# A last norm by row: weighted rows turned inside the last output projection, scaled in place behind it

**Profile.** The page is one execution under the profiler, slowest core; times in us unless marked ns, Lnnn a source line. Parts: engine busy times, 40 slices in busy tenths (PEclk is TensorE's granted clock), DMA queues, the critical chain, the costliest instruction groups (busy, mean ns, idle before and its releaser), DMA issues.

```text
span 3596.9 us, 49257 instructions
## 1 busy us (share of the span) xinstructions
PE 3335.9 (93%) x18887; PEld 2691.6 (75%) x18887; DVE 2303.0 (64%) x3840; ACT 1495.9 (42%) x2609; POOL 945.6 (26%) x487
## 2 busy tenths in 40 slices
PE   5998899799999999999969999988999999999997
PEld 3776688677887777888757777876779777788876
DVE  6887888763556765555557757896536554556564
ACT  4665365333344124322456655653334421342233
POOL 1003243211132224222510043432111521422242
PEclk9999999899999999999979999998999999999999
DMA  4434455444743522111221123544449211221112
GB/s 169 130 110 136 118 151 142 121 110 127 280 152 103 159 84 82 49 36 36 82 106 57 50 71 86 158 129 122 115 125 337 77 53 53 65 72 36 36 52 90
DMA packets 569015, 383.83 MB, mean 107 GB/s; under 512 B 67802, under 2 KB 522445, under 8 KB 568781
## 3 DMA queue, kind: packets, MB, share of 16 engines
q1 hardware_dynamic: 568781, 380.68, 35.2%
HBM read 299.01 MB, written 80.54 MB: 106 GB/s over the span
## 4 chain that ended last, share of the span: by engine, by line
PE 71%; DVE 16%; DMA 4%; issue 4%; ACT 4%; SPq 1%; POOL 1%; DVEq 0%; ACTq 0%; POOLq 0%
PE bank L230 55%; DVE dnp_conv L1767 3%; DVE dnp_diag_term L1845 2%; DVE h_lo L684 1%; PE bank L2289 1%; DMA dn_planes<-dnp_inv_t 1%; DVE dnp_diag_inv L1848 1%; DVE res_ada_sums L279 1%; PE bank L2492 1%; DVE res_h L672 1%; PE bank L2519 1%; PE bank L1457 1%; PE bank L2533 1%; POOL w_lo L212 1%; PE bank L2065 1%
## 5 line engine op out<-in xcount | busy, mean ns | idle before, releaser
L230 PE MATMUL bank<-h_hi,w_hi 128*128 128x512 f32 x3616 | 1478.1, 409 | 52.6 <-DVE h_lo L126 16.0
L230 PE MATMUL bank<-h_lo,w_hi 128*128 128x512 f32 x3616 | 1427.2, 395 | 0.0
L230 PE MATMUL bank<-h_hi,w_lo 128*128 128x512 f32 x3616 | 1427.0, 395 | 0.0
L212 POOL TENSOR_TENSOR w_lo<-w_raw,w_hi 128x1024 fp32r<-128x1024 f32 x262 | 653.1, 2494 | 1424.9 <-ACT w_hi L203 1424.9
L230 PEld LDWEIGHTS bank<-h_hi,w_hi 128*128 128x128 f32 x3616 | 691.2, 191 | 232.4 <-issue 60.5
L230 PEld LDWEIGHTS bank<-h_lo,w_hi 128*128 128x128 f32 x3616 | 692.3, 191 | 149.4 <-issue 13.2
L230 PEld LDWEIGHTS bank<-h_hi,w_lo 128*128 128x128 f32 x3616 | 689.9, 191 | 150.3
L1767 DVE SCALAR_TENSOR_TENSOR dnp_conv<-dnp_raw,dn_conv_w,dnp_conv 128x512 f32<-128x512 f32 x288 | 263.6, 915 | 243.1 <-ACT dnp_conv L1589 235.8
L203 ACT ACTIVATE w_hi<-w_raw 128x1024 fp32r<-128x1024 f32 x292 | 306.0, 1048 | 81.9 <-DMA w_raw<-in_pool_w_in 24.9
L721 DVE SCALAR_TENSOR_TENSOR x_res<-bank,mod_gate,x_res 128x512 f32<-128x512 f32 x128 | 95.9, 750 | 262.3 <-PE bank L230 261.3
L783 ACT ACTIVATE res_sq<-x_res 128x512 f32<-128x512 f32 x160 | 101.1, 632 | 316.9 <-DVE x_res L721 313.7
(11 more groups left out here) (314 smaller groups left out, 4483.5 us busy)
## 6 DMA issues: line engine op xcount, KB each, us to landing
dnr_in<-dn_planes SPq DMA_DIRECT2D x112, 512.0 KB, 6.9
dn_planes<-y SPq DMA_DIRECT2D x192, 256.0 KB, 2.5
w_raw<-in_dn_w_in SPq DMA_DIRECT2D x64, 512.0 KB, 4.4
w_raw<-in_swa_w_in SPq DMA_DIRECT2D x36, 512.0 KB, 3.6
w_raw<-in_rg_w_in SPq DMA_DIRECT2D x32, 512.0 KB, 5.0
w_raw<-in_rg_w_out SPq DMA_DIRECT2D x32, 512.0 KB, 3.9
w_raw<-in_dn_w_out SPq DMA_DIRECT2D x32, 512.0 KB, 4.0
w_raw<-in_pool_w_in SPq DMA_DIRECT2D x32, 512.0 KB, 4.4
```

Of the source, the lines that this page charges most:

```text
L212: alu.tensor_tensor(self.lo[j % SLOTS][:, :, :], self.raw[j % 2][:, :, :], self.hi[j % SLOTS][:, :, :].bitcast(F32), ALU.subtract).then_in ...
L230: ins = self.nc.tensor.matmul(out, w[slot][:, k, :], x[:, k, cols], start=(k == 0 and n == 0), stop=(k == KT - 1 and n == 2))
```

**Starting point.**

| what | value |
|---|---|
| time, median of 3 runs | 3600.72 us (3597.53 to 3604.08) |
| span of the profiled execution | 3596.9 us |
| PE busy | 3335.9 us, 93% |
| DVE busy | 2303.0 us, 64% |
| ACT busy | 1495.9 us, 42% |
| POOL busy | 945.6 us, 26% |
| share of PE in the chain that ended last | 71% |

**Reference program.**

```python
def rms_norm(x, w):
    xf = x.astype(jnp.float32)
    y = xf * lax.rsqrt(jnp.mean(xf * xf, axis=-1, keepdims=True) + EPS)
    return (y * w.astype(jnp.float32)).astype(x.dtype)

def reference(x, c, ...):
    for layer in range(DEPTH):          # DEPTH = 4
        h = rms_norm(x, norm_w[layer]) * (1.0 + scale) + shift
        y = ...                         # the layer's mixer, ending in  @ w_out
        x = x + gate * y
    return rms_norm(x, final_norm_w)
```

**Patch.** In the last layer's phase, ScalarE multiplies each tile of x by its final weights in place, right after squaring it. One step later TensorE turns that tile's four 128 x 128 blocks, between two multiplications, and VectorE (even steps) or ScalarE (odd steps) copies them into a stage that holds the whole chunk as rows. The sum over the partitions is made by four matmuls with the squares as the stationary operand and one column of ones, so that each row's sum is a column entry on the partition of that row. ScalarE takes the root, VectorE the reciprocal, and both scale the staged rows in place, 128 rows of 1,024 at a time, before SyncE stores them. Chunk 0's rows are scaled and stored while chunk 1 is multiplied. The second buffer of squares, the buffers of the other norms and the matching loops behind the projection are gone in this phase.

```diff
@@ -511,6 +511,8 @@
 
 
 NHF = 4
+ROWS = CH // P
+TURN_LAG = 1
 RING, SUMS = (0, 4), (5, 7)
 
 
@@ -530,18 +532,24 @@
     if not final:
         core.norms += 1
     with ExitStack() as ctx:
-        sq = [core.sb(f"{tag}_sq{i}", [P, CH], F32, ctx) for i in range(2)]
+        sq = [core.sb(f"{tag}_sq{i}", [P, CH], F32, ctx) for i in range(1 if final else 2)]
         total = [core.sb(f"{tag}_sq_total{i}", [P, CH], F32, ctx) for i in range(NCH)]
-        rstd = core.sb(f"{tag}_rstd", [P, CH], F32, ctx)
-        logv = core.sb(f"{tag}_log", [P, CH], F32, ctx)
-        hf = [core.sb(f"{tag}_h{i}", [P, CH], F32, ctx) for i in range(NHF)]
+        if not final:
+            rstd = core.sb(f"{tag}_rstd", [P, CH], F32, ctx)
+            logv = core.sb(f"{tag}_log", [P, CH], F32, ctx)
+            hf = [core.sb(f"{tag}_h{i}", [P, CH], F32, ctx) for i in range(NHF)]
         s_xt = core.sem(f"{tag}_x_transposed")
         if final:
-            stage = [core.sb(f"{tag}_stage{i}", [P, D], F32, ctx) for i in range(2)]
-            s_norm = core.sem(f"{tag}_normalized")
-            s_tout = core.sem(f"{tag}_out_transposed")
+            stage = [core.sb(f"{tag}_stage{c}", [P, ROWS, D], F32, ctx) for c in range(NCH)]
+            row_rms = core.sb(f"{tag}_row_rms", [P, NCH, ROWS], F32, ctx)
+            row_scale = core.sb(f"{tag}_row_scale", [P, NCH, ROWS], F32, ctx)
...
@@ -577,8 +585,16 @@
                     sp.wait_ge(core.table_copied, 1)
                     sp.dma_start(core.swa_table, core.table_in.unsqueeze(1).broadcast_to([HQ, QW, REL]))\
                         .then_inc(core.table_stored, 16)
+            def store_rows(c):
+                for t in range(ROWS):
+                    sp.wait_ge(s_stage[t % 2], 2 * c + t // 2 + 1)
+                    at = half * HALF + c * CH + t * P
+                    sp.dma_start(A["out"][0, at:at + P, :], stage[c][:, t, :]).then_inc(s_out, 16)
+
             for j in range(0 if ingest else len(steps)):
                 w.load_to(sp, tile0 + j + 3)
+                if final and j == KT + 5:
+                    store_rows(0)
                 if split_ab and j == 5:
                     core.fence(sp)
                     sp.dma_start(wab[:, :, :], A["dn_w_in"][0].rearrange("(t p) n -> p t n", p=P)[:, :, 4 * D:4 * D + 16])\
@@ -595,13 +611,8 @@
                 load_x(core, A, sp, half + 1)
             core.clear_last(sp)
             if final:
-                for t in range(HALF // P):
-                    for i in range(2):
-                        sp.wait_ge(s_stage[i], t + 1)
-                    at = half * HALF + t * P
-                    sp.dma_start(A["out"][0, at:at + P, :], stage[t % 2][:, :]).then_inc(s_out[t % 2], 16)
-                for i in range(2):
-                    sp.wait_ge(s_out[i], 16 * (HALF // P // 2))
+                store_rows(NCH - 1)
+                sp.wait_ge(s_out, 16 * NCH * ROWS)
             core.leave_sp(sp, cleared=True)
 
         @block.tensor
@@ -612,8 +623,24 @@
 
             def sum_squares(c):
                 pe.wait_ge(s_add, KT * c + KT)
+                if final:
+                    for t in range(ROWS):
+                        ins = nc.tensor.matmul(core.bank[SUMS[c]][:, t:t + 1], total[c][:, t * P:t * P + P],
+                                               core.ones[:, 0:1], start=True, stop=True)
+                    ins.then_inc(s_sum, 1)
+                    return
                 nc.tensor.matmul(core.bank[SUMS[c]][:, :], core.ones[:, :], total[c][:, :], start=True, stop=True)\
                     .then_inc(s_sum, 1)
+
+            def turn_x(j):
+                c, d = steps[j]
+                pe.wait_ge(s_xw, j + 1)
+                if j >= 2:
+                    pe.wait_ge(s_rows[j % 2], j // 2)
+                for t in range(ROWS):
+                    ins = nc.tensor.transpose(core.bank[2 + j % 2][:, t * P:t * P + P],
+                                              x[:, d, c * CH + t * P:c * CH + t * P + P], core.ident[:, :])
+                ins.then_inc(s_tout, 1)
 
             for j, (c, d) in enumerate(steps):
                 if j >= 2:
@@ -631,8 +658,13 @@
                                each_k=core.y_is_split(c) if d == 0 else None)
                 if d == 0 and c:
                     sum_squares(c - 1)
+                if final and j > TURN_LAG - 1:
+                    turn_x(j - TURN_LAG)
                 if late and j >= 6 and j % 2 == 0:
                     late.reduce(pe, (j - 6) // 2)
+            if final:
+                for j in range(len(steps) - TURN_LAG, len(steps)):
+                    turn_x(j)
             if final or ada:
                 sum_squares(NCH - 1)
             else:
@@ -642,18 +674,6 @@
             if ada:
                 for t in range(len(ada.blocks)):
                     ada.reduce(pe, t)
-            if final:
-                for t in range(HALF // P):
-                    c = t // 4
-                    for g in range(2):
-                        n = 2 * t + g
-                        pe.wait_ge(s_norm, 8 * c + 4 * g + 4)
-                        if t:
-                            pe.wait_ge(s_stage[g], t)
-                        for k in range(4):
-                            ins = nc.tensor.transpose(core.bank[2 + n % 2][:, k * P:k * P + P],
-                                                      x[:, 4 * g + k, t * P:t * P + P], core.ident[:, :])
-                        ins.then_inc(s_tout, 1)
             pe.wait_ge(s_x, len(steps) - 1)
             core.leave(pe, "pe")
 
@@ -662,10 +682,6 @@
             m = c * KT + k
             if k == 0:
                 dve.wait_ge(s_r, c + 1)
-            if final:
-                nc.vector.scalar_tensor_tensor(x[:, k, cs[c]], x[:, k, cs[c]], core.final_w[:, k:k + 1],
-                                               rstd[:, :], op0=ALU.mult, op1=ALU.mult).then_inc(s_norm, 1)
-                return
             if m >= NHF:
                 dve.wait_ge(core.h_split[m % 2], split0 + (m - NHF) // 2 + 1)
             col = (layer + 1) * KT + k
@@ -696,6 +710,11 @@
             nc.scalar.activation(h_hi[:, k, cs[c]], hf[m % NHF][:, :], ACT.Identity,
                                  bias=core.modB[:, col:col + 1]).then_inc(s_hi, 1)
 
+        def rows_of(j):
+
+            c, d = steps[j]
+            return stage[c][:, :, d * P:d * P + P], core.bank[2 + j % 2][:, :].rearrange("p (t k) -> p t k", t=ROWS)
+
         @block.vector
         def _(dve):
             core.enter(dve)
@@ -705,9 +724,26 @@
                 dve.wait_ge(s_sq, j + 1)
                 if d:
                     dve.wait_ge(s_add, j)
-                    nc.vector.tensor_tensor(total[c][:, :], total[c][:, :], sq[j % 2][:, :], ALU.add).then_inc(s_add, 1)
+                    nc.vector.tensor_tensor(total[c][:, :], total[c][:, :], sq[j % len(sq)][:, :], ALU.add).then_inc(s_add, 1)
                 else:
-                    nc.vector.tensor_copy(total[c][:, :], sq[j % 2][:, :]).then_inc(s_add, 1)
+                    nc.vector.tensor_copy(total[c][:, :], sq[j % len(sq)][:, :]).then_inc(s_add, 1)
+
+            def take_rows(j):
+
+                if j % 2 == 0:
+                    dve.wait_ge(s_tout, j + 1)
+                    nc.vector.tensor_copy(*rows_of(j)).then_inc(s_rows[0], 1)
+
+            def scale_rows(c):
+
+                dve.wait_ge(s_rms, c + 1)
+                nc.vector.reciprocal(row_scale[:, c, :], row_rms[:, c, :]).then_inc(s_rs, 1)
+                dve.wait_ge(s_rs, c + 1)
+                for i in range(2):
+                    dve.wait_ge(s_rows[i], KT // 2 * (c + 1))
+                for t in range(0, ROWS, 2):
+                    nc.vector.tensor_scalar(stage[c][:, t, :], stage[c][:, t, :], row_scale[:, c, t:t + 1], None,
+                                            op0=ALU.mult).then_inc(s_stage[0], 1)
 
             if not ingest:
                 core.lower_y(dve, nc.vector, 0, range(0, KT, 2))
@@ -724,6 +760,12 @@
                     add_square(j - 1)
                 if j == len(steps) - 1:
                     add_square(j)
+                if final:
+                    if j >= TURN_LAG:
+                        take_rows(j - TURN_LAG)
+                    if j == KT + 3:
+                        scale_rows(0)
+                    continue
                 if c > 0 and not ada:
                     norm_dve(dve, c - 1, d)
                 if ada and c > 0:
@@ -737,14 +779,12 @@
                     norm_dve(dve, 0, k)
             if late:
                 late.finish(dve)
-            for k in range(KT):
+            for k in range(0 if final else KT):
                 norm_dve(dve, NCH - 1, k)
             if final:
-                for t in range(HALF // P):
-                    dve.wait_ge(s_tout, 2 * t + 1)
-                    if t >= 2:
-                        dve.wait_ge(s_out[t % 2], 16 * (t // 2))
-                    nc.vector.tensor_copy(stage[t % 2][:, 0:CH], core.bank[2][:, :]).then_inc(s_stage[0], 1)
```

(75 more changed lines are left out.)

**Estimate beforehand.** TensorE was taken as the bounding engine: 3600.7 - 18 (second half's tail) - 23.4 (first half's restart) + 27 (thirty groups between multiplications) = 3586.3 us. Predicted 3586 us, range 3576 to 3598.

**After the run.** The edit hardly moved the run time (-0.46%).

| | before | after |
|---|---|---|
| time, median of 5 runs | 3600.5 us | 3582.37 us |
| lowest to highest | 3597.53 to 3604.08 us | 3576.32 to 3589.67 us |
| span of the profiled execution | 3596.9 us | 3580.6 us |

The kernel became faster by 0.46%: the ratio is 0.9954, 95% interval 0.9941 to 0.9967, or 17 us (12 to 21); the two medians are 18.1 us apart. M is the start of its first multiplication, T the end of its sixteenth; "restart" is the next phase's first ScalarE copy in the first half, and the end of the span in the second.

What follows compares the result with a forecast made beforehand.

Steps and rivals of the forecast that it cites:

- The tails: Behind the last multiplication of each half: shorter work there saves 18 us in the second half, 23.4 us in the first.
- a store of 2.6 us: End of the second half: a store of 2.6 us, overlapping others, within a tail of about 10.3 us.
- The restart of the first half: Next phase's first copy after the first half's last multiplication: about 7.3 us instead of 30.7, saving 23.4 us.
- the loads of the next rows: End of first half: loads of x, landing 4.5 to 10.6 us after issue, should hardly hold back the restart.
- The price between the multiplications: In the last projection: thirty groups of four transposes between multiplications on TensorE, 0.9 us each, cost 27 us.
- The sum: Whole kernel: 3600.7 - 18 - 23.4 + 27 = 3586.3 us.
- The other side: Between multiplications: each group breaks the stream, costing 1.08 plus 0.4 us; thirty cost 44 us, time about 3604 us.
- The added work of ScalarE and VectorE: During the last projection: their added work fits into a step of 24 matmuls, about 5.4 us.
- The last scalings: Second half's tail: two scalings of 1,024 columns per engine take about 2.2 us.

**Why the forecast came out, and which of its terms was wrong.**

The kernel became 0.46% faster by the ratio of its runs (median 3600.5 us before, 3582.4 us after; the forecast was 3586). In what follows T is the end of a half's sixteenth and last multiplication, a group is the four 128 x 128 transposes of one tile, and the lengths of stretches are those of one profiled execution of each kernel. The main cause is that the work behind T shrank from 30.7 to 9.4 us in the first half and from 28.4 to 12.2 us in the second, 37.5 us together, while the 16 multiplications ahead of T grew by 18.1 us over both halves. With all transposes, row copies, scalings and stores put back behind the projection, but the new norm and its row stage kept, the kernel took 3588.6 us, against 3598.5 us for the kernel before: in the profiled executions the new norm's form with its stage is worth 8.0 us, and the place of the transposes and what follows them another 11.5 us. The timed runs, 0.9968 and 0.9954 of the kernel before with overlapping intervals, show the first part clear of noise, but not the size of the second.

- **The tails, forecast at -18 and -23.4 us: right in kind, each about 2 us too large.** They gave 16.2 and 21.4 us. In the second half the forecast let a store of 2.6 us end the program. Four stores of 512 KB were issued within 2.8 us and shared about 420 GB/s, so 2.1 MB took about 5 us: the first was issued at 3573.9 us, right after VectorE's first scaling, and transfers ran from about 3574.6 to 3579.9 us.
- **The restart of the first half: the transfers held it a little.** The forecast said that the loads of the next rows should hardly hold it. They were issued 1.0 us ahead of T instead of 5.5 us, because SyncE's program, in order, first waited for the scaled rows of chunk 0 (to 1816.0 us) and then for weight buffers (to 1826.2 us); TensorE then waited 3.1 us for x. ScalarE was busy with its last scalings until 7.8 us after T anyhow, about as forecast, and then idle for 1.63 us until the first transposes of x were done. With every transpose made twice, where x came earlier, the next phase's first copy followed ScalarE's last scaling after 0.35 us. So the late loads cost about 1.3 us, most of what this tail was forecast too short.
- **The price between the multiplications, forecast at 27 us: this term was mis-sized; it measured 18.1 us.** The step that failed is the reading of a row: "x8", 1.08 us, was taken for four transposes with four weight loads. The chain counts matmuls alone, as x24 for each multiplication shows, so x8 is eight transposes, two groups; the note on that row ahead of the forecast is wrong in the same way. A group alone thus took 0.54 us at that row's granted clock of 1.00, not 1.08, and between multiplications it took 0.44 us, not 0.9. Fourteen groups, not fifteen, stand ahead of T in each half: 6.2 us per half, 12.3 us in all; putting the transposes back behind the projection shortened the multiplications by 6.4 us per half. A row of the kernel before settles the count, its 64 transposes of the second half as 64 entries (lines by form, 3565 to 3597 us):

```profile
L654 PE MATMUL bank<-ident,x_res 128*128 128x128 f32 x64 | 10.1, 309 | 11.5 <-DVE res_stage L747 11.4
```

- **What the forecast left out there: 5.8 us.** At the boundary between the chunks, behind the ninth multiplication, TensorE waited 2.5 us for the sum of squares of chunk 0 (1.4 us before). The addition it waited for took 1.75 us instead of 0.68 us: GpSimd was subtracting for the next weight tile at the same time, which in the kernel before began only 6.2 us behind the end of the same multiplication, not 0.5 us ahead of it. With every transpose made twice GpSimd was done 0.9 us ahead of the addition; it took 0.68 us, and TensorE's wait was 1.4 us again. In the kernel after, eight matmul entries of one column came next, and the multiplication behind them ran at a mean granted clock of 0.78 over 7.6 us, where it had been 1.00 before. Against that, a wait of 0.8 us for a weight tile, which the kernel before had behind the tenth multiplication, is gone. The whole boundary went from 8.8 to 11.1 us, of which the group there is 0.5 us: 1.8 us per half are lost. The rest lies ahead of that, in the first nine multiplications: about 0.2 us in the first half and 1.7 us in the second. The groups are not what makes the boundary slow: with the transposes put back behind the projection it took 11.6 us without any group, and the 16 multiplications still took 94.9 us a half, against 92.3 us before on the mean. The lines of the kernel before, two of its chain and one of GpSimd's timeline, first half:

```profile
1771.40 0.69 DVE res_sq_total L708
...
1772.13 1.14 PE bank L615 x2
```

```profile
1776.96 4.75 POOL L212 TENSOR_TENSOR w_lo<-w_raw,w_hi 128x1024 fp32r<-128x1024 f32 x2 [11.02 <-ACT w_hi L203]
```

- **The sum.** Forecast -18 - 23.4 + 27 = -14.4 us; measured in the profiled executions -16.2 - 21.4 + 18.1 = -19.5 us, in the timed runs -17 us (12 to 21). That the forecast came near the time is in part luck: the groups were priced 15 us too high and the loss at the boundary, 5.8 us, was left out, and the 9 us that remain were partly offset by about 2 us too much in each tail.
- **The other side, that a group breaks the stream at 1.48 us (3604 us): refuted.** With every transpose made twice the kernel took 3584.7 us; 28 more groups lengthened the multiplications by 6.7 us.
- **The added work of ScalarE and VectorE fits into a step: right on the whole, with one exception at the boundary.** Nowhere else in the second half's 16 multiplications did the profile find TensorE waiting for more than 0.4 us, although ScalarE now waited 37.7 us for VectorE's additions, since one buffer of squares is left (before, it had waited 44.8 us for the updates of x instead).

The last scalings show the engines apart: 1,024 columns took VectorE 0.75 us and ScalarE 1.14 us (lines of the kernel after, by form, 3569 to 3581 us: xcount | busy us, mean ns | idle before):

```profile
L823 ACT ACTIVATE res_stage<-res_stage,res_row_scale 128x1024 f32<-128x1024 f32 x2 | 2.2, 1142 | 0.2 <-DVE res_row_scale L740 0.2
L745 DVE TENSOR_SCALAR res_stage<-res_stage,res_row_scale 128x1024 f32<-128x1024 f32 x2 | 1.4, 750 | 0.0
L727 DVE TENSOR_TENSOR res_sq_total<-res_sq_total,res_sq 128x512 f32<-128x512 f32 x2 | 1.4, 686 | 0.8 <-ACT res_sq L844 0.8
```

The forecast gave both engines 2.2 us for two. The Trainium skill, page "VectorE: DVE Perf Modes", section "Mode 2×_2P — use both read ports for one tensor", says that an operation with a single tensor source, in SBUF, can use both read ports for it and yield two results per cycle, for float32 too, and that an operation on two tensors cannot use this mode. The trace agrees: VectorE scaled 1,024 float32 columns in 0.75 us and needed 0.69 us to add 512.

On the stretched addition, the trace comes first: 1.75 us, from 1781.69 us, with GpSimd's subtraction running from 1780.54 to 1782.89 us (VectorE, then GpSimd, in the timeline of the kernel after, 1774 to 1794 us):

```profile
1781.69 1.75 DVE L727 TENSOR_TENSOR res_sq_total<-res_sq_total,res_sq 128x512 f32<-128x512 f32 x1
...
1780.54 2.35 POOL L212 TENSOR_TENSOR w_lo<-w_raw,w_hi 128x1024 fp32r<-128x1024 f32 x1 [1.22 <-ACT w_hi L203]
```

The Trainium skill, page "GPSIMD Engine Reference", section "1. Specifications", states that GpSimd's SBUF interfaces are shared with VectorE and contend with VectorE instructions that have two SBUF inputs. This addition has two, and the trace agrees: 1.75 us beside GpSimd's subtraction, 0.68 us without it.

What stays open: what sets TensorE's granted clock at the start of the phase and behind the boundary. The first two multiplications took 13.1 us at 0.84 in both halves of the kernel after, and 11.7 to 11.9 us at 0.94 and 0.95 with doubled transposes. The kernel before itself had 0.83 there in its first half and 0.95 in its second, so what the start cost more is not shown to be a price of the change. Whether a second buffer of squares would shorten the boundary was not tried.

**What to carry to other kernels.**

Work on the bounding engine that stands behind the last product, in a chain with copies and stores, can be cheaper between products: here a group of four transposes occupies 0.44 us in the stream, and behind it 0.63 us by itself at the same granted clock of 1.00 and 0.87 to 0.97 us where the clock was about 0.55, plus waits for copies. Put a scale that is known last on the far side of the transposes, where it needs one column per row, so that only the scale and one store wait for the sum. Before pricing a row of a profile, check its count against a group whose content is known, of the same kind: 64 transposes are 64 entries, but the four one-column sums of a chunk stand as x8. Also check the granted clock of the row's stretch.

**What the runs showed of the hardware.**

Four 128 x 128 float32 transposes between other matmuls took 0.44 us, 0.11 us each, and eight took 0.87 us. With nothing around them, behind the projection of the kernel before, eight took 1.96 us at a granted clock of 0.50 (the 1.2 GHz level), after TensorE had stood idle for 8.0 us, and 1.08 us at 1.00 (2.4 GHz) 10 us later; in between TensorE had run nothing but transposes. Windows of the kernel before (as below):

```profile
3580.60:3583.40 2.80, 2.67 (x12) 0.50 0.46 187
3590.30:3593.40 3.10, 2.13 (x16) 1.00 0.72 293
```

A wait of TensorE followed by eight one-column matmul entries (1.05 us) was followed by a lower granted clock, 0.78 over the next 7.0 to 7.6 us: after a wait of 2.5 us in the kernel after, and after one of 1.4 us with doubled transposes. Before, a wait of 1.4 us followed by the 512-column sum (1.14 us) left it at 1.00. With the transposes put back behind the projection the clock stood at 0.50 during the one-column sum itself (1.87 us), after a wait of 1.9 us; so that the one-column sum is what lowers the clock is not shown. The windows of the kernel after, then of the run with doubled transposes, of the kernel before, and of the run with transposes behind show it (TensorE's busy us (entries), granted clock, DMA share, GB/s):

```profile
1784.50:1792.10 7.60, 7.60 (x31) 0.78 0.45 132
```

```profile
1774.30:1781.30 7.00, 7.00 (x26) 0.78 0.25 75
```

```profile
1773.30:1779.40 6.10, 5.45 (x24) 1.00 0.00 0
```

```profile
1769.40:1771.30 1.90, 1.87 (x9) 0.50 0.61 174
```
